# Diagonal tap matrices of a depthwise convolution: computed by GpSimd, or loaded by a converting DMA per head

**Profiler page.** The page is one execution under the profiler, slowest core; times in us unless marked ns, Lnnn a source line. Parts: engine busy times, 40 slices in busy tenths (PEclk is TensorE's granted clock), DMA queues, the critical chain, the costliest instruction groups (busy, mean ns, idle before and its releaser), DMA issues.

```text
span 1068.1 us, 14811 instructions; the slowest of 8 cores (1061.8 to 1068.1 us)
## 1 busy us (share of the span) xinstructions
PE 979.3 (92%) x5070; PEld 470.0 (44%) x5070; DVE 550.2 (52%) x754; ACT 496.7 (47%) x679; POOL 166.1 (16%) x166
## 2 busy tenths in 40 slices
PE   2588798999999889999997999999999999999996
PEld 0234433444444434344443444444444444444685
DVE  5588665677887787634477742124211421223224
ACT  3375464988898898713433453003310331023211
POOL 4101110533552300107314010000000000000000
PEclk9689899999999999999999999999999999999998
DMA  9973012454536323593245989902020102001202
GB/s 227 186 201 76 17 15 41 58 86 70 74 57 97 46 29 46 80 225 136 80 159 101 201 176 161 214 16 79 1 80 1 60 20 79 1 1 79 80 1 80
DMA packets 23098, 91.75 MB, mean 86 GB/s; under 512 B 2545, under 2 KB 7282, under 8 KB 15986
## 3 DMA queue, kind: packets, MB, share of 16 engines
q0 software_dynamic: 12960, 45.09, 27.4%
q1 hardware_dynamic: 10066, 45.71, 12.4%
HBM read 119.11 MB, written 16.78 MB: 127 GB/s over the span
## 4 chain that ended last, share of the span: by engine, by line
PE 77%; DVE 7%; DMA 7%; issue 5%; ACT 2%; POOL 2%; DVEq 0%; SPq 0%; ACTq 0%; POOLq 0%
PE bank L629 21%; PE bank L612 21%; PE bank L529 5%; PE bank L587 5%; PE bank L510 4%; PE bank L557 3%; PE bank L425 3%; DMA wma<-wma 3%; PE bank L495 3%; PE bank L437 2%; PE bank L406 2%; PE bank L574 2%; PE bank L518 2%; DMA xb<-x 1%; DMA wg_s<-wg 1%
## 5 line engine op out<-in xcount | busy, mean ns | idle before, releaser
L629 PE MATMUL bank<-hid,w_s 128*128 128x512 bf16 (+1 forms) x1280 | 222.5, 336 | 0.0
L612 PE MATMUL bank<-hT,w_s 128*128 128x512 bf16 x1024 | 222.3, 379 | 0.0
L629 PEld LDWEIGHTS bank<-hid,w_s 128*128 128x128 bf16 x1280 | 125.2, 98 | 96.7
L612 PEld LDWEIGHTS bank<-hT,w_s 128*128 128x128 bf16 x1024 | 100.2, 98 | 122.2 <-issue 2.3
L910 ACT ACTIVATE hid<-bank 128x512 bf16<-128x512 f32 x128 | 76.4, 597 | 133.3 <-PE bank L612 133.2
L1271 DVE TENSOR_TENSOR hid<-hid 128x512 bf16<-128x512 bf16 x128 | 53.6, 425 | 141.4 <-ACT hid L910 141.3
L1491 POOL TENSOR_SCALAR dg<-identf_s,vecs 128x128 bf16<-128x128 f32 x32 | 74.0, 2323 | 40.2 <-PE bank L437 40.2
L510 PE MATMUL bank<-hT,wg_s 128*128 128x512 bf16 x256 | 61.5, 387 | 4.8 <-ACT g2b L860 3.9
L587 PE MATMUL bank<-mg,wout_s 128*128 128x512 bf16 x256 | 58.2, 387 | 7.0 <-DVE xp L1246 4.4
L557 PE MATMUL bank<-hT,wg_s 128*128 128x512 bf16 x256 | 56.5, 379 | 3.2 <-ACT g L876 1.9
L425 PE MATMUL bank<-hT,wx 128*128 128x512 bf16 x256 | 57.7, 379 | 0.0
(11 more groups left out here) (165 smaller groups left out, 1249.1 us busy)
## 6 DMA issues: line engine op xcount, KB each, us to landing
w_s<-w POOLq DMA_DIRECT2D x16, 1024.0 KB, 29.0
xb<-x SPq DMA_DIRECT2D x8, 1024.0 KB, 12.0
wmb_s<-wmb POOLq DMA_DIRECT2D x16, 512.0 KB, 7.4
xp<-x SPq DMA_DIRECT2D x8, 1024.0 KB, 9.3
x_scr<-xp SPq DMA_DIRECT2D x8, 1024.0 KB, 9.8
wma<-wma POOLq DMA_DIRECT2D x4, 1024.0 KB, 20.4
x2a<-x_scr SPq DMA_DIRECT2D x4, 1024.0 KB, 6.2
x2b<-x_scr SPq DMA_DIRECT2D x4, 1024.0 KB, 8.8
```

Source lines behind the costliest of these rows:

```text
L612: ins = e.matmul(banks[W1B[i % 4]][:], lhsT=w1[:, ff, k, :], rhs=hT[:, b, k, :], start=k == 0, stop=k == 7)
L629: ins = e.matmul(banks[W2B[i % 3]][:, 0:cs.stop - cs.start], lhsT=w2[:, j, f, :], rhs=hid[:, f, cs], start=f == 0, stop=f == 31)
```

**Old kernel.**

| what | value |
|---|---|
| time, median of 3 runs | 1067.65 us (1066.96 to 1076.6) |
| profiled execution, span of its slowest core | 1068.1 us |
| spans of the 8 cores in it | 1061.8 to 1068.1 us |
| TensorE matmul busy | 979.3 us, 92% |
| VectorE, ScalarE busy | 52%, 47% |
| GpSimd busy | 166.1 us, 16%; 74.0 us of it in the 32 multiplications |
| DMA moved | 91.75 MB, mean 86 GB/s |

**Task.**

```python
h = modulate(rms_norm(x, g_mix), sh1, sc1)              # (2048, 1024) on each core
ux, uy, uf, ug = split(h @ w_in)                        # 1024 | 1024 | 512 | 2048 columns
xc = depthwise_conv(ux, conv_w, conv_b)                 # width 4, per channel: b + sum_k up[:, k:k+t] * w[k]
# the same for 256 context tokens; xc goes into the gates of a two-way linear recurrence
y_a = (bidir_rglru(xc_ctx, xc, w_a, b_a, w_x, b_x, lam) * gelu(uy)) @ w_lru_out
y_b = fourier_mix(uf) @ w_f_out
x = x + gt1 * ((sigmoid(ug[:, :1024]) * y_a + sigmoid(ug[:, 1024:]) * y_b) @ w_out)
x = x + gt2 * (square(relu(modulate(rms_norm(x, g_mlp), sh2, sc2) @ w1)) @ w2)
return rms_norm(x, g_final)
```

**Patch.** The host lays the diagonal matrices out in memory as float32, one block of 128 x 4 x 128 per head (256 KB). GpSimd issues one DMA per head, which converts to bf16, at the place in its program where it computed the four products; the wait for the buffer stays. The identity matrix, its tile and its load by SyncE go, and TensorE waits on the DMA's semaphore.

```diff
+    dgw_d = din("dgw", [8, 128, 4, 128])
-    identf_d = din("identf", [128, 128], F32)
...
     def sp_prog(e):
         e.dma_start(out=vecs[:], in_=vecs_d).then_inc(d_vec, 16)
         e.dma_start(out=pos[:], in_=pos_d).then_inc(d_pos, 16)
-        e.dma_start(out=identf[:], in_=identf_d).then_inc(d_id, 16)
...
         def conv(h, b):
             i = 10 * h + 5 + b
             if b == 0:
-                e.wait_ge(p_dg, 4 * (h + 1))
+                e.wait_ge(d_dg, 16 * (h + 1))
                 e.wait_ge(p_zero, 4)
...
-        def diag(h):
-            if h == 0:
-                e.wait_ge(d_id, 16)
-                e.wait_ge(d_vec, 16)
-            else:
+        def load_taps(h):
+            if h > 0:
                 e.wait_ge(pe_f, 10 * h)
-            for k in range(4):
-                e.tensor_scalar(out=dg[:, k, :], in0=identf[:], scalar1=vecs[:, V_CW + k * 8 + h:V_CW + k * 8 + h + 1],
-                                scalar2=None, op0=ALU.mult).then_inc(p_dg, 1)
+            e.dma_start(out=dg[:], in_=dgw_d[h]).then_inc(d_dg, 16)
...
-        diag(0)
+        load_taps(0)
...
-        diag(1)
+        load_taps(1)
         load_x(2)
         for h in range(8):
...
             if h < 6:
-                diag(h + 2)
+                load_taps(h + 2)
...
+    dgw = np.zeros((8, 128, 4, 128), np.float32)
+    for k in range(4):
+        dgw[:, np.arange(128), k, np.arange(128)] = conv_w[k].reshape(8, 128)
+    shared["dgw"] = dgw
```

More of the change, by code:

```diff
@@ L172, in build_program @@
     o += 3072
-    identf = at("identf_s", [128, 128], F32, o)
     fcm = at("fcm", [128, 256], BF16, o + 512)
@@ L209, in sem @@
         return es.enter_context(nc.semaphore(name))
-    d_vec, d_pos, d_id, d_four = sem("d_vec"), sem("d_pos"), sem("d_id"), sem("d_four")
+    d_vec, d_pos, d_dg, d_four = sem("d_vec"), sem("d_pos"), sem("d_dg"), sem("d_four")
     d_x = [[sem("d_x%d_%d" % (n, i)) for i in range(2)] for n in range(4)]
@@ L237, in build_program @@
     pe_p, pe_q, pe_ny, a_p, a_ny, v_yf = sem("pe_p"), sem("pe_q"), sem("pe_ny"), sem("a_p"), sem("a_ny"), sem("v_yf")
-    pe_f, v_f, p_dg = sem("pe_f"), sem("v_f"), sem("p_dg")
+    pe_f, v_f = sem("pe_f"), sem("v_f")
     pe_g, a_g, a_exp, a_sqg, a_mult = (
@@ L1665 @@
         fc, ctab, stab, alt, midrow = _dft_tables()
-        _CACHE["consts"] = dict(pos=_pos_table(), fc=fc, ctab=ctab, stab=stab, alt=alt, midrow=midrow,
-                                identf=np.eye(128, dtype=np.float32))
+        _CACHE["consts"] = dict(pos=_pos_table(), fc=fc, ctab=ctab, stab=stab, alt=alt, midrow=midrow)
     cst = _CACHE["consts"]
```

**Effect.** The kernel needs nearly the same time, 0.39% less.

| | before | after |
|---|---|---|
| time, median of 22 runs each | 1069.54 us | 1065.76 us |
| ratio, 95% interval | | 0.9961 (0.9944 to 0.9978) |
| profiled execution, slowest core | 1068.1 us | 1069.3 us |
| GpSimd busy | 166.1 us | 93.8 us |
| DMA moved | 91.75 MB | 92.74 MB |

The change makes the kernel faster by 0.39%, about 4.2 us of 1069.54. The median of before rests on more runs than the three shown at first, and they put it 1.9 us higher; the ratio is what counts. The medians are over all 22 runs, while ratios here leave out the few in which the cores of one die ran slower at a lower clock. The differences between kernels are small beside the scatter of the slowest core, so the stages are compared core by core as well.

The account below looks back on a forecast made before the run. The prediction took TensorE to bound the kernel through the eight heads of the recurrent branch. It summed 1067.65 - 4.0 (sixth head's wait and clock) + 0.6 (start) = 1064.3 us, with 8 chances in 10 for 1061.0 to 1067.8 us.

Parts of the forecast that it names:

- The wait and the clock: Sixth head, modulation-weights load: 2.3 us of TensorE's 2.96 us wait goes, and the clock's fall behind it (1.7 us): 4.0 us less.
- No gain in the other heads: Other seven heads: no engine of the chain waits behind GpSimd's multiplications, so nothing more is gained.
- The rival: All heads: GpSimd's 32 multiplications cost time by holding up VectorE or the loads behind them; no chance given.
- The price at the start: Kernel start, where DMA is 0.94 busy: added tap traffic costs 0.6 us at TensorE.
- The step that failed: Kernel start: 192 KB more at 207 GB/s delays later input slices by 0.9 us, 0.6 us of it reaching TensorE.
- The sum: Whole kernel: 1067.65 - 4.0 + 0.6 = 1064.3 us; within 1% had chance 0.95.

**Why the prediction was right, and which term was wrong.**

**The main cause.** The kernel became faster by 0.39% (about 4.2 us; ratio 0.9961, interval 0.9944 to 0.9978) because in one head out of eight GpSimd no longer multiplies ahead of a weight load that TensorE is about to wait for. In the sixth head's turn the load of the next modulation weights stood in GpSimd's program behind the four multiplications; it went out at 355.65 us, though TensorE had freed the buffer some 3 us before. TensorE waited 2.96 us for it, and over the next 6 us its granted clock was 0.71 to 0.72. With the multiplications all kept, and only that head's loads issued ahead of them, the kernel took 0.9964 of the time before (0.9945 to 0.9984) in one timing; another, 0.9999 (0.9963 to 1.0035), could not decide, though in both the part of the program around that wait took 58.0 to 58.6 us on every core, against 61.9 on the median core before. With the taps of seven heads loaded by DMA and only that one head's set still multiplied it took 1.0030 (0.9998 to 1.0062). With that one set alone loaded it took 0.9949 (0.9932 to 0.9966). Apart from that one timing, the kernels that free this load gain, and those that do not, do not.

**The wait and the clock: right.** Forecast were 2.3 us less wait for this load and 1.7 us for the fall of the granted clock behind it, 4.0 us together. On the median of eight cores the wait fell from 2.7 to 0.5 us, and the stretch from the last 512-column matmul of the recurrent input projection to the first merge gate fell from 61.9 to 58.1 us. That is 3.8 us: 2.2 of wait, and the remaining 1.6 agree with the clock. On core 0, where the wait before was only 1.4 us, the clock had not fallen and the stretch went from 58.8 to 58.5: the gain was not the same on all cores.

The granted clock of 0.71 is an average over a stretch. Cut finer, the same core of the kernel before stands at 1.00 until 364.8 us and at 0.50 in these pieces behind it:

```profile
364.00:364.80 0.80, 0.80 (x18) 0.62 (x19) 0.17 (x2) 0.00 (x0) 0.00 (x0) 1.00 1.03 184
366.00:367.00 1.00, 1.00 (x4) 0.36 (x3) 1.00 (x2) 0.71 (x1) 0.00 (x0) 0.50 0.00 0
367.00:368.00 1.00, 1.00 (x4) 0.39 (x3) 1.00 (x2) 0.99 (x3) 0.00 (x0) 0.50 0.02 8
```

The Trainium skill ("TensorE: Matmul & The Clock Gate", Part 1) gives this clock gate two states, 1.2 and 2.4 GHz. The trace agrees: the finer pieces show half the full clock and the full clock, and 0.71 is a mixture of the two.

**No gain in the other heads: right.** The rival was that 72 us less work on GpSimd would speed up VectorE or the loads everywhere. Over all heads TensorE's waits on VectorE are the same to a tenth in both kernels, 2.8 us for the input of the convolution and 2.5 for its output (in total, times, longest; core 4, the kernel before first):

```profile
PE bank L425 <- DVE uxp L1147: 2.8, 5, 0.6
PE bank L437 <- DVE xc L1158: 2.5, 6, 1.2
...
PE bank L423 <- DVE uxp L1145: 2.8, 5, 0.6
PE bank L435 <- DVE xc L1156: 2.5, 6, 1.1
```

The loads stand behind the multiplications in other heads too, but there TensorE has more to do before it needs them. In the third head of the kernel before, core 4, the modulation weights go out just as late, and with 16 matmuls of the Fourier output projection in between their product starts without a wait:

```profile
197.45 11.15 POOL L1491 TENSOR_SCALAR dg<-identf_s,vecs 128x128 bf16<-128x128 f32 x4 [3.76 <-PE bank L437]
...
209.66 0.55 POOL L1457 DMA_DIRECT2D wmb_s<-wmb  x1
...
214.86 3.92 PE L518 MATMUL bank<-yfT,wfo_s 128*128 128x512 bf16 x16
218.93 0.54 PE L540 MATMUL bank<-siluc,wmb_s 128*128 128x1 bf16 x16
```

VectorE's operations beside the multiplications did not get faster without them either. The views below are the same stretch of a head on core 4, the kernel before first:

```profile
198.05 4.97 DVE L1198 TENSOR_TENSOR_SCAN mult<-aa,mult 128x2304 bf16<-128x2304 f32 x1
203.13 1.23 DVE L1203 TENSOR_TENSOR mult<-mult,mult 128x2048 bf16<-128x2048 bf16 x1
204.53 1.23 DVE L1208 TENSOR_TENSOR yt<-mult,yt 128x2048 bf16<-128x2048 bf16 x1 [0.17 <-DVE mult L1203]
205.67 2.55 DVE L1181 SCALAR_TENSOR_TENSOR thi<-thi,xc 128x2304 bf16<-128x2304 bf16 x1
```

```profile
197.28 4.95 DVE L1196 TENSOR_TENSOR_SCAN mult<-aa,mult 128x2304 bf16<-128x2304 f32 x1
202.33 1.23 DVE L1201 TENSOR_TENSOR mult<-mult,mult 128x2048 bf16<-128x2048 bf16 x1
203.72 1.23 DVE L1206 TENSOR_TENSOR yt<-mult,yt 128x2048 bf16<-128x2048 bf16 x1 [0.17 <-DVE mult L1201]
204.87 2.55 DVE L1179 SCALAR_TENSOR_TENSOR thi<-thi,xc 128x2304 bf16<-128x2304 bf16 x1
```

**The price at the start: wrong.** Forecast were 0.6 us more, from 192 KB of added transfers at the 207 GB/s of a stretch in which DMA is 0.94 busy. Nothing came later. The median core began the Fourier projection at 47.8 us in place of 48.6, and the first convolution matmul of 512 columns at 104.9 in place of 105.9. The last input slice, which releases GpSimd again, came at 66.3 in place of 66.7. The step that failed is the one that put the added bytes in front of the later input slices and took 0.6 us of them as reaching TensorE. The added load, the first head's taps, stands last in GpSimd's queue of that stage, behind all that TensorE waits for; on core 1 it landed 38.1 us after its issue and was not read before 101 us. The load that went away, the identity's 64 KB, stood ahead of the first input slice. What the trace shows of it is one order in all profiled kernels: in the five that load the identity first, GpSimd is released by that slice at 14.0 to 14.3 us and the Fourier projection begins at 48.2 to 48.6 (medians of eight cores); in the three that load it later or never, at 13.2 to 13.6 and 47.5 to 47.8. Core 4 of the kernel before, then after:

```profile
14.25 2.28 POOL L1496 DMA_DIRECT2D wma<-wma  x4 [13.57 <-DMA xb<-x]
```

```profile
13.80 2.27 POOL L1489 DMA_DIRECT2D wma<-wma  x4 [13.10 <-DMA xb<-x]
```

Whether this start is worth anything in the time stays open: with the identity's load moved behind the input (which also holds back GpSimd's first multiplications and three loads behind them by some 10 us) the kernel took 1.0019 of the time before (0.9998 to 1.0040), with both that and the new order 0.9960 (0.9941 to 0.9979), no better than the change.

**The sum.** The forecast was 3.4 us less, at 1064.3 us with a range of 1061.0 to 1067.8; measured were 4.2 us less by the ratio, at 1065.76 us. The absolute time is 1.5 us above the forecast because the forecast started from 1067.65 us, the median of three runs, and the median of 22 is 1069.54. The interval of the ratio stands for 2.4 to 6.0 us, so the whole time alone could not have told the forecast with the price of 0.6 us from one without it; the traces of the start show that the price was wrong.

**What to carry to other kernels.**

Look at an engine that both computes and issues loads as a queue: what its computing costs is decided by the load that stands right behind it, not by its busy time. Here 28 of the 32 multiplications could go without a gain, and the other four were worth some 4 us. Putting three loads ahead of those four gave 0.9964 of the time against 0.9961, in the timing that could decide, without a new tensor or any added traffic. Before adding traffic to a full stage, ask what in it is behind the new bytes in its queue; and where the slowest of eight cores scatters more than the effect, compare the stage where the change acts core by core.

**What the runs showed of the hardware that was not expected.**

**The same four multiplications took 11.15 us or 2.34 us.** What differed is VectorE's work beside them. In the kernel before, core 4, they start at 343.45 us and end at 354.60, just after VectorE's SCALAR_TENSOR_TENSOR in these rows:

```profile
344.05 4.97 DVE L1198 TENSOR_TENSOR_SCAN mult<-aa,mult 128x2304 bf16<-128x2304 f32 x1
...
351.66 2.55 DVE L1181 SCALAR_TENSOR_TENSOR thi<-thi,xc 128x2304 bf16<-128x2304 bf16 x1
354.13 0.15 DVE L1224 TENSOR_TENSOR modL<-bank,vecs 128x2 f32<-128x2 f32 x1
354.35 0.69 DVE L1147 CAST uxp<-bank 128x512 bf16<-128x512 f32 x1
```

All of its large operations from 344.05 to 354.21 read two tensors from the on-chip buffer. When the multiplications were moved behind the loads they ran from 353.48 to 355.82, beside copies out of TensorE's banks. The Trainium skill ("SBUF — State Buffer", "SBUF: two separate sides") has the two engines share one pair of ports as an exclusive lock, taken by VectorE operations with two inputs there against a GpSimd operation that reads there; whichever starts first holds it for its whole length, and "the other fully blocks". The trace agrees on GpSimd's side: the first of the four multiplications, over by the start of VectorE's scan, took 0.60 us, and the second, beside the whole scan of 4.97 us, 5.31 us. VectorE's operations kept their durations (1.23 us with and without, the scan 4.97 and 4.95), so VectorE never was the loser to an extent that shows. That the lock is the cause was not tried by itself.

**A shorter wait lowered the clock, and a longer one did not.** In the kernel that loads seven heads' taps and multiplies the eighth's, core 2 waited 1.6 us for the modulation weights and had a granted clock of 0.59 in the stretch behind it; core 3 waited 2.2 us and kept 1.00. The rows are the wait and the stretch behind it, first core 2, then core 3:

```profile
359.10 0.54 PE L542 MATMUL bank<-siluc,wmb_s 128*128 128x1 bf16 x16 [1.57 <-DMA wmb_s<-wmb]
...
360.00:363.00 3.00, 3.00 (x9) 1.14 (x10) 3.00 (x3) 2.06 (x3) 0.00 (x0) 0.59 0.53 89
```

```profile
361.90 0.54 PE L542 MATMUL bank<-siluc,wmb_s 128*128 128x1 bf16 x16 [2.18 <-DMA wmb_s<-wmb]
...
363.00:366.00 3.00, 3.00 (x16) 1.37 (x14) 3.00 (x3) 1.78 (x3) 0.00 (x0) 1.00 0.14 26
```

So a shorter wait of TensorE can be worth more than its length, but not on every core, and the length of this one wait does not tell on which.
